# Order of TensorE, ScalarE and VectorE around the softmax of the first attention, with modulation chunks 7 to 9 in columns of the banks of chunks 5 and 6

## The edit

- Chunks 7, 8 and 9 go to free columns of banks 3, 2 and 3. Chunk 7 follows chunks 5 and 6 with no wait, and chunk 8 waits for `take(5)` alone.
- VectorE normalises the three parts of the probabilities one after the other; `take(6)` to `take(9)` stand after its copy of `PT[:, 2]` and wait for chunk 9.
- TensorE transposes the first four heads when they are ready, then runs the first half of chunk 9, the other four heads, the second half of chunk 9, and `S0`.
- The copy of `PT[:, 0]` moves from VectorE to ScalarE. The gated retention is transposed into banks 4 and 5 instead of 2 and 3.
- The first projection product waits for its own half of `w_out`, not for both halves.
- Semaphores that counted one event each become steps of `att_a` (signalled by ScalarE) and `att_v` (signalled by VectorE), and `pt_a` counts ScalarE's copies of `PT`; where they stand and what they order is as before.

```diff
...
 KN_BANK = (7, 4)
-ADA_BANK = {4: 1, 5: 2, 6: 3, 7: 2, 8: 3, 9: 0, 10: 4, 11: 5}
+ADA_BANK = {4: 1, 5: 2, 6: 3, 7: 3, 8: 2, 9: 3, 10: 4, 11: 5}
+ADA_COLS = {c: slice(0, P) for c in range(4, 12)} | {7: slice(P, 2 * P), 8: slice(P, 2 * P), 9: slice(2 * P, 3 * P)}
...
@@ -2163,20 +2164,20 @@
                                       start=(k == 0), stop=(k == KD - 1))
                         last.then_inc(S.yh if t == 0 else S.used, 1)
 
-            def ada(c):
-
-
-
+            def ada(c, k0=0, k1=KD):
 
                 n = ada_chunk(c)
-                landed_wait(pe, n)
+                if k0 == 0:
+                    landed_wait(pe, n)
                 w = ring_at(n).rearrange("p (k m q j) -> p k q m j", k=KD, m=4, q=4)
-                for k in range(KD):
+                for k in range(k0, k1):
                     for q in range(4):
-                        last = mm(psum[32 * q:32 * q + 32, ADA_BANK[c], 0:P].rearrange("p (m j) -> p m j", m=4),
+                        last = mm(psum[32 * q:32 * q + 32, ADA_BANK[c], ADA_COLS[c]]
+                                  .rearrange("p (m j) -> p m j", m=4),
                                   csil[:, k:k + 1].broadcast_to([P, 32]), w[:, k, q],
                                   start=(k == 0), stop=(k == KD - 1))
-                last.then_inc(S.used, 1)
+                if k1 == KD:
+                    last.then_inc(S.used, 1)
 
             pe.wait_ge(S.in_cst, 32)
...
@@ -2324,36 +2325,42 @@
                           start=True, stop=True)
             last.then_inc(S.sc, 1)
 
-            pe.wait_ge(S.ro_n, 1)
+            pe.wait_ge(S.att_a, 5)
             ada(5)
             ada(6)
+            ada(7)
             pe.wait_ge(S.mod_ev, 2)
-            ada(7)
-
-            for part in range(2):
-                pe.wait_ge(S.sm, part + 1)
+            ada(8)
+
+            def turn_heads(part):
+
                 for k in range(2):
                     for h in range(4 * part, 4 * part + 4):
                         last = nc.tensor.transpose(psum[:, 4 + 2 * k + part, (h % 4) * P:(h % 4 + 1) * P],
                                                    Sb[:, h, k * P:(k + 1) * P], C("ident"))
-            last.then_inc(S.p_tr, 1)
-            pe.wait_ge(S.mod_ev, 3)
-            ada(8)
+                return last
+
+            pe.wait_ge(S.sm, 1)
+            turn_heads(0)
+            ada(9, 0, 4)
+            pe.wait_ge(S.sm, 2)
+            turn_heads(1).then_inc(S.p_tr, 1)
+            ada(9, 4, KD)
             pe.wait_ge(S.sm, 3)
             for h in range(MH):
                 last = nc.tensor.transpose(psum[:, h // 4, (h % 4) * P:(h % 4 + 1) * P], S0[:, h, :], C("ident"))
             last.then_inc(S.p_tr, 1)
 
             pe.wait_ge(S.gated, 1)
-            pe.wait_ge(S.mod_ev, 5)
+            pe.wait_ge(S.pt_a, 1)
             for a in range(4):
                 for t in range(T):
-                    last = nc.tensor.transpose(psum[:, 2 + a // 2, (a % 2) * NT + t * P:(a % 2) * NT + (t + 1) * P],
+                    last = nc.tensor.transpose(psum[:, 4 + a // 2, (a % 2) * NT + t * P:(a % 2) * NT + (t + 1) * P],
                                                ro[:, t, a * P:(a + 1) * P], C("ident"))
             last.then_inc(S.rg_mm, 1)
 
-            pe.wait_ge(S.p_ev, 3)
-            ada(9)
+            pe.wait_ge(S.p_ev, 1)
+            pe.wait_ge(S.pt_a, 2)
             for h in range(MH):
                 r = slice(64 * (h % 2), 64 * (h % 2) + 64)
                 i = h // 2
@@ -2366,16 +2373,18 @@
             def gate_rows(i, first, bank):
 
                 pe.wait_ge(S.mod2, i + 1)
+                if i == 0:
+                    pe.wait_ge(S.mod_ev, 6)
                 for k in range(KD):
                     last = mm(psum[:, bank + k // 4, (k % 4) * P:(k % 4 + 1) * P],
                               modc[:, first + k:first + k + 1].broadcast_to([P, P]), C("ident"), start=True, stop=True)
                 last.then_inc(S.gt_mm, 1)
 
-            for half in range(2):
-                landed_wait(pe, AT["w_out"] + half)
-            pe.wait_ge(S.g_ev, 1)
+            pe.wait_ge(S.att_a, 6)
             for t in range(T):
                 for half in range(2):
+                    if t == 0:
+                        landed_wait(pe, AT["w_out"] + half)
                     w = ring_at(AT["w_out"] + half).rearrange("p (k n) -> p k n", k=KD)
                     for k in (4, 5, 6, 7, 0, 1, 2, 3):
...
-            nc.scalar.copy(PT[:, 1, :, :], psum[:, 4:6, :].rearrange("p a b -> p (a b)")).then_inc(S.p_ev, 1)
+            nc.scalar.copy(PT[:, 1, :, :], psum[:, 4:6, :].rearrange("p a b -> p (a b)")).then_inc(S.pt_a, 1)
+            act.wait_ge(S.p_tr, 2)
+            nc.scalar.copy(PT[:, 0, :, :], psum[:, 0:2, :].rearrange("p a b -> p (a b)")).then_inc(S.pt_a, 1)
             act.wait_ge(S.rg_mm, 2)
-            nc.scalar.copy(mixT[:, 4:8, :], psum[:, 2:4, :].rearrange("p a b -> p (a b)")).then_inc(S.g_ev, 1)
+            nc.scalar.copy(mixT[:, 4:8, :], psum[:, 4:6, :].rearrange("p a b -> p (a b)")).then_inc(S.att_a, 1)
             act.wait_ge(S.pv_mm, 1)
             nc.scalar.copy(mixT[:, 0:2, :], b_(6)).then_inc(S.mix_ev, 1)
...
@@ -2701,10 +2712,10 @@
 
             def take(c):
 
-                dve.wait_ge(S.used, ada_chunk(c) + 1)
+                dve.wait_ge(S.used, ada_chunk(9 if c == 6 else c) + 1)
                 if c > 4:
                     dve.wait_ge(S.mod_ev, c - 4)
-                link(v.tensor_tensor(diag, psum[:, ADA_BANK[c], 0:P].rearrange("p (m j) -> p m j", m=4),
+                link(v.tensor_tensor(diag, psum[:, ADA_BANK[c], ADA_COLS[c]].rearrange("p (m j) -> p m j", m=4),
                                      C("eye32").unsqueeze(1).broadcast_to([P, 4, 32]), ALU.mult))
                 last = v.tensor_reduce(modc[:, 4 * c:4 * c + 4], diag, AX, ALU.add)
...
@@ -2798,18 +2809,14 @@
             dve.wait_ge(S.mod_ev, 2)
             v.tensor_tensor(modc[:, 16:24], modc[:, 16:24], V("b_ada", 16, 24), ALU.add).then_inc(S.mod2, 1)
             normal(1, Sb, slice(0, 4), slice(8, 12), NT)
-            take(6)
             normal(2, Sb, slice(4, 8), slice(12, 16), NT)
             normal(3, S0, slice(0, 8), slice(0, 8), P)
-            take(7)
             dve.wait_ge(S.p_tr, 1)
             v.tensor_copy(PT[:, 2, :, :], psum[:, 6:8, :].rearrange("p a (b c) -> p (a b) c", c=P)).then_inc(S.p_ev, 1)
-            take(8)
-            dve.wait_ge(S.p_tr, 2)
-            v.tensor_copy(PT[:, 0, :, :], psum[:, 0:2, :].rearrange("p a (b c) -> p (a b) c", c=P)).then_inc(S.p_ev, 1)
+            for c in range(6, 10):
+                take(c)
             dve.wait_ge(S.pv_mm, 1)
             v.tensor_copy(mixT[:, 2:4, :], b_(7).rearrange("p (a b) -> p a b", a=2)).then_inc(S.mix_ev, 1)
-            take(9)
...
```

More of the change, by code:

```diff
@@ L196, in build @@
             in_pos in_mla hT0 silu_c xn xn_tr affine hT mod1 mod2 pj_mm pj_ev_a pj_ev_v
[L197 to L200, removed]
+            qn_tr uq_mm rot_tr knope kn_ev sc sm ex nm
+            p_tr p_ev pv_mm mix_ev rqk_tr rqkT rs_mm sT ret rg_mm uq_ev cb_mm ro_mm
+            rg_s gated gt_mm gtB ff_mm ff_rl ff_sq ff_st y2_mm out_done dve act pool
+            ln_s ln_v in_meta meta_v meta_s meta_n hk in_dn g2_mm g2_ev conv cvs
             ba_mm ba_ev sq nsq nr nrmd side_ev br_mm mg mgd z1 zc afv zl zk zm za zw zo zov lg_mm cmb
@@ L203, in build @@
             gram ab rd_mm rd_v rd_a u_mm uv landed8 s_mm sv vn_mm vn_v o_mm o_v os orv on on_tr
-            mod_ev flag sel xg xgv sct yv yh idx hrow xr0 landed9 perm entries
+            mod_ev pt_a flag sel xg xgv sct yv yh idx hrow xr0 landed9 perm entries att_a att_v
             """.split()
@@ L2105, in _ @@
             pool.wait_ge(S.in_mla, 48)
-            pool.wait_ge(S.ro_n, 1)
+            pool.wait_ge(S.att_a, 5)
             g = gnB[:, 0:1, :].broadcast_to([P, T, 512])
@@ L2224, in _ @@
             last.then_inc(S.rqk_tr, 1)
-            pe.wait_ge(S.qn, 1)
+            pe.wait_ge(S.att_v, 1)
             for a in range(3):
@@ L2255, in _ @@
             last.then_inc(S.rg_mm, 1)
-            pe.wait_ge(S.qnT, 1)
+            pe.wait_ge(S.att_v, 2)
             pe.wait_ge(S.in_mla, 48)
@@ L2260, in _ @@
                 if i == 2:
-                    pe.wait_ge(S.meta_h, 1)
+                    pe.wait_ge(S.att_a, 2)
                 if i == 3:
@@ L2272, in _ @@
                 elif i == 1:
-                    pe.wait_ge(S.rS, 1)
+                    pe.wait_ge(S.att_a, 3)
                 else:
@@ L2300, in _ @@
                 last.then_inc(S.knope, 1)
-            pe.wait_ge(S.rot, 1)
+            pe.wait_ge(S.att_v, 3)
             pe.wait_ge(S.uq_ev, 4)
@@ L2312, in _ @@
             ada(4)
-            pe.wait_ge(S.rotT_v, 1)
-            pe.wait_ge(S.rotT_a, 1)
+            pe.wait_ge(S.att_v, 4)
+            pe.wait_ge(S.att_a, 4)
             for part in range(2):
@@ L2519, in _ @@
```

(24 more changed lines are left out.)

## The computation

```python
def first_block(x, c, ...):
    x = layer_norm(x, ln_in_g, ln_in_b)
    c_act = jax.nn.silu(c)
    mod = c_act @ w_ada[l] + b_ada[l]
    sh1, sc1, gt1, sh2, sc2, gt2 = [m[:, None, :] for m in jnp.split(mod, 6, axis=-1)]
    h = x * (1.0 + sc1) + sh1
    proj = h @ w_in[l]
    q_c, kv_c, k_r, r_q, r_k, r_v, r_g = jnp.split(proj, IN_OFFSETS, axis=-1)
    a = mla_mixer(...)          # two query blocks of 128, 8 heads; softmax, then p @ v
    r = retention_mixer(...)
    y = jnp.concatenate([a, r], axis=-1) @ w_out[l]
    x = layer_norm(ALPHA * x + gt1 * y, ln1_g[l], ln1_b[l])
    h = x * (1.0 + sc2) + sh2
    f = jnp.square(jax.nn.relu(h @ w_ff1[l])) @ w_ff2[l]
    return layer_norm(ALPHA * x + gt2 * f, ln2_g[l], ln2_b[l])
```

## Baseline

| what | value |
|---|---|
| time before, median of 3 runs | 919.72 us (918.04 to 920.28) |
| the profiled execution: its own time | 917.63 us |
| the profiled execution: span in the profile | 915.8 us |
| TensorE busy | 876.0 us (96% of the span) |
| VectorE busy | 360.9 us (39%) |
| ScalarE busy | 176.7 us (19%) |
| GpSimd busy | 90.9 us (10%) |
| chain that ended last: TensorE, VectorE, DMA, ScalarE | 79%, 7%, 6%, 2% of the span |
| DMA over the span | 218.40 MB, mean 238 GB/s |

### One profiled run, no edit

How to read it: one execution, slowest core, us unless ns; L and a number is a source line. 1 busy time by engine, 2 the same in 40 slices (tenths; PEclk the granted TensorE clock), 3 DMA queues, 4 the chain that set the end, 5 groups by cost and what they waited for, 6 DMA issues and landing times.

```text
span 915.8 us, 11949 instructions
## 1 busy us (share of the span) xinstructions
PE 876.0 (96%) x4900; PEld 543.7 (59%) x4900; DVE 360.9 (39%) x834; ACT 176.7 (19%) x364; POOL 90.9 (10%) x90
## 2 busy tenths in 40 slices
PE   6999899999999999999999999999999999999984
PEld 3446756766667764688878878577455333333331
DVE  5646816433223338464276311662255111101014
ACT  4126612100000000421341211350021111101001
POOL 0045303301011110300000000000020000000000
PEclk9999999999999999999999999999999999999999
DMA  9998857543334446034253123102988999999993
GB/s 371 430 420 307 325 233 299 207 183 150 129 129 161 193 193 240 1 103 172 92 200 151 31 82 111 74 8 92 379 355 299 371 403 425 418 423 422 420 414 121
DMA packets 24669, 218.40 MB, mean 238 GB/s; under 512 B 3657, under 2 KB 3937, under 8 KB 10018
## 3 DMA queue, kind: packets, MB, share of 16 engines
q1 hardware_dynamic: 21330, 205.76, 56.4%
q0 software_dynamic: 3280, 11.82, 3.5%
HBM read 218.75 MB, written 2.10 MB: 241 GB/s over the span
## 4 chain that ended last, share of the span: by engine, by line
PE 79%; DVE 7%; DMA 6%; SPq 3%; ACT 2%; issue 2%; DVEq 0%; POOLq 0%; ACTq 0%
PE psum L2402 12%; PE psum L2424 9%; PE psum L524 8%; PE psum L477 6%; PE psum L1428 6%; PE psum L2190 4%; DMA scr<-in_gates 4%; PE psum L2383 3%; PE psum L2162 3%; PE psum L786 3%; PE psum L1483 3%; PE psum L1452 3%; DMA ring<-in_stream 2%; PE psum L2134 2%; PE psum L604 2%
## 5 line engine op out<-in xcount | busy, mean ns | idle before, releaser
L2402 PE MATMUL psum<-hT,ring 128*128 128x256 f32 x512 | 115.4, 379 | 1.1 <-issue 1.1
L2402 PEld LDWEIGHTS psum<-hT,ring 128*128 128x128 f32 x512 | 97.1, 190 | 26.7 <-issue 14.2
L524 PE MATMUL psum<-hT,ring 128*128 128x272 f32 (+2 forms) x320 | 72.7, 388 | 0.0
L524 PEld LDWEIGHTS psum<-hT,ring 128*128 128x128 f32 x320 | 60.6, 190 | 11.3 <-issue 0.4
L477 PE MATMUL psum<-hT,ring 128*128 128x256 f32 x256 | 59.8, 391 | 0.0
L2424 PE MATMUL psum<-scr 128*128 128x512 f32 x128 | 59.5, 592 | 0.0
L2863 DVE TENSOR_TENSOR scr<-ring 128x512 f32<-128x512 f32 x16 | 11.1, 692 | 121.6 <-PE psum L2424 121.6
L1428 PE MATMUL psum<-ring,hT 128*32 128x512 f32 (+1 forms) x240 | 56.7, 594 | 2.1 <-DMA scr<-in_gates 2.0
L2190 PE MATMUL psum<-ring,hT 128*128 128x512 f32 (+1 forms) x128 | 53.1, 574 | 2.2 <-ACT hT L2495 2.1
L477 PEld LDWEIGHTS psum<-hT,ring 128*128 128x128 f32 x256 | 48.9, 194 | 7.3 <-issue 0.2
L1428 PE MATMUL psum<-scr,hT 128*64 128x512 f32 (+1 forms) x192 | 51.8, 615 | 1.1 <-issue 1.1
(11 more groups left out here) (562 smaller groups left out, 1252.1 us busy)
## 6 DMA issues: line engine op xcount, KB each, us to landing
ring<-in_stream SPq DMA_DIRECT2D x54, 2048.0 KB, 10.2
ring<-in_gates SPq DMA_DIRECT2D x9, 2048.0 KB, 22.7
ring<-in_downs SPq DMA_DIRECT2D x14, 1024.0 KB, 21.1
scr<-in_gates SPq DMA_DIRECT2D x6, 2048.0 KB, 26.0
scr<-in_gates SPq DMA_DIRECT2D x8, 1024.0 KB, 25.1
scr<-in_downs SPq DMA_DIRECT2D x8, 1024.0 KB, 15.9
scr<-in_stream SPq DMA_DIRECT2D x3, 2048.0 KB, 18.9
rowB<-in_rows POOLq DMA_DIRECT2D x5, 1024.0 KB, 12.2
```

The source lines that it names most:

```text
L524: last = mm(psum[:, g % 4, cols], w[:, k, m * P:(m + 1) * P], hT[:, k, cols], start=(k == 0), stop=(k == KD - 1))
L2402: last = mm(psum[:, f if f < 4 else 0, 0:NT], w[:, k, m * P:(m + 1) * P], hT[:, k, META:L2], start=(k == 0), stop=(k == KD - 1))
```

## Measured

The edit hardly moved the run time (-0.34%).

| what | before | changed |
|---|---|---|
| time, median | 918.32 us (917.51 to 920.28, 6 runs) | 915.38 us (913.38 to 916.17, 6 runs) |
| ratio to before | | 0.9966, 95% interval 0.9953 to 0.9979 |
| the profiled execution: its own time | 917.63 us | 915.25 us |
| the profiled execution: span | 915.8 us | 913.4 us |

The change makes the kernel faster by 2.9 us, with an interval of 1.9 to 4.3 us.

The account below looks back on a forecast made before the run. The prediction took a chain through VectorE's normalisation and copy and TensorE's transposes and chunks to set the product's start. Starting it at 112.2 instead of 114.97 us gave 919.7 - 2.7 = 917.0 us, range 915.5 to 918.8.

Parts of the forecast that it names:

- the base of the sum: Time of the old kernel, taken as 919.7 us, from which the saving of 2.7 us was subtracted to give 917.0 us.
- the forecast saving of 2.7 us: Start of the product with the values: at 112.2 us instead of 114.97, 2.7 us earlier.
- The range's lower edge: Fastest whole-kernel time in the predicted range of 915.5 to 918.8 us: 915.5 us.
- TensorE's order behind the extraction: TensorE from chunk 8 at 104.29 us through turns, half chunks and S0 transposes; after ScalarE's copy the product starts at 112.2.
- the turns of heads and half chunks: TensorE after chunk 8: two turns of 8 transposes, half of chunk 9 behind each, about 0.9 us each, 106.2 to 109.9.
- the extractions on VectorE are hidden: VectorE's extractions of chunks 6 to 9 end near 113 us, before the product with the values does.
- the output projection's weights have landed in time: Output projection wants its weights near 115.2 us; both transfers, at 426 GB/s, should have landed by about 112.
- The rival in which earlier transfers hold it up: Two more 2 MB transfers delay the projection's weights to 121.5 us: 923.2 us; slower by over 0.3% had chance 0.05.
- the gain passes to the end: After the product, work is bound by TensorE or starts from its progress, so the whole 2.7 us reaches the kernel's end.

## Afterwards

### Why the prediction came out as it did

**The main cause.** The kernel became faster because TensorE, which has the most to do between the extraction of modulation chunk 5 and the product of the softmax with the values, has one chunk less to do there: chunk 7 now runs in time in which TensorE used to wait for VectorE. That stretch was 10.62 us and is 8.23 us in the changed kernel, 8.24 us in a second profile of it. With chunk 7 alone put back behind the extraction it was 9.98 us, so this step is 1.75 of the 2.39 us. Taken one at a time, the other steps are small. Chunk 9 taken off the end of the stretch is 0.16 us: put back whole, behind the copies, it gave 8.39 us. The extractions' new place is worth nothing by itself: with those of chunks 6 and 7 back at their old places among VectorE's normalisations the stretch was 8.23 us. The remaining 0.5 us were not tried singly; by the two chains the copy of `PT[:, 0]` on ScalarE, 1.02 us instead of 1.24 on VectorE, is 0.2 us of it.

**The step that failed is the base of the sum, "919.7 - 2.7 = 917.0 us".** The prediction subtracted its saving from the median of three runs, 919.72 us. Six runs of the same old kernel have a median of 918.32 us, and two later sets of 35 and 17 runs 917.87 and 917.84 us. The base was 1.4 to 1.9 us too high, over half of the 2.39 us that the stretch gained. From 918.32 us the forecast saving of 2.7 us would have given 915.6 us, and the saving that the profile shows, 2.39 us, 915.9 us; 915.38 us was measured. The range's lower edge, 915.5 us, was set 1.5 us below a sum with this base, and it left too little room for how single runs of one kernel differ: the changed kernel's six runs lie between 913.38 and 916.17 us. On which side of the edge the median falls is partly luck: a second set of 12 runs of the changed kernel has 916.51 us, inside the range.

**The forecast of TensorE's order behind the extraction was right in its mechanism and 0.3 us short.** From chunk 8's start at 104.29 us to the product at 112.2 us it allowed 7.9 us, and 8.23 us came. The term that was mis-sized is the turns of heads and half chunks: they were put at 0.9 us each, and the chain shows 1.01 to 1.02 us for each of the four.

**That the extractions on VectorE are hidden** held: with two of them moved back the stretch stayed at 8.23 us.

**That the output projection's weights have landed in time** held: in the changed kernel's chain the projection's first matmul stands directly behind the last of the product, at 117.97 us. The rival in which earlier transfers hold it up did not occur.

**That the gain passes to the end** held as far as the traces can follow it, and it could not have been read from the spans of the first two profiles alone. There the changed kernel began the stretch 2.37 us later, nearly all of it lost in its input projection, the old kernel lost 1.69 us at 549 us, and the spans still differ by 2.4 us. Both losses belong to the execution: a second profile of the old kernel also ends its input projection at 70.9 us instead of 68.4, and a second profile of the changed kernel ends it at 69.5 us instead of 70.8; the loss at 549 us is not in the second profile of the old kernel. What lies between is the same in all eight profiles. From the start of the product to the first matmul of the router, which chooses the experts in the second block, it is 553.4 to 553.5 us in five of them. In the other three it is 555.2 us, and each of these met one later stretch at TensorE's lower clock level: the old kernel at 549 us, the changed kernel's second profile at 367 us, and the kernel with three more multiplications at 375 us. So what the product gains or loses at its start arrives whole at the router. Behind it the program takes 244.7 to 246.3 us, in no order that follows the change. With three more multiplications of a chunk's size ahead of the product the stretch grew by 8.55 us over the changed kernel's 8.23, and the median by 8.60 us, from 916.51 to 925.11 us: a loss at this place reaches the end.

**What stays open.** The same two kernels differ by 2.9 us (1.9 to 4.3) in the first measurement and by 1.4 us (0.6 to 2.1) in the second; 2.0 us fits both, and the 2.39 us of the stretch lie 0.3 us outside the second. With chunk 7 put back the kernel should have lost 1.75 us against the changed one and its median was 0.2 us lower (916.28 beside 916.51 us). The two kernels' profiles show where it went in one execution of each: with chunk 7 put back the product started 1.95 us later (115.56 beside 113.61 us), and then the changed kernel alone lost 1.69 us to the lower level at 367 us, so that the first matmuls of the router stand only 0.2 us apart (669.0 and 668.8 us). Whether the other runs of the two went the same way is not shown. Their mean granted clock, 0.9928 with chunk 7 put back and 0.9913 without, does not decide it: in the two profiles it is 0.991 and 0.992, the other way round. The 0.64 us that the stretch gains over the old kernel with chunk 7 put back lie just inside the interval of that kernel's measured gain, 0.5 to 2.7 us, so it may be chance.

### What to carry to other kernels

When one engine has idle time ahead of a wait and the same engine's work sets the end behind it, look for work that waits only because of where its result is put: a free column range in another PSUM bank moved 1.95 us of matmuls across the wait. Count what the bounding engine has to do from the event that releases it, since work on the other engines in that stretch may be moved for nothing. For a gain of 0.3%, compare the stretch in the trace, which repeats to 0.01 us where the clock is full, and take the base from as many runs as the result will have.

### What the runs showed of the hardware

- Idle time may cost twice. In one of two executions of the old kernel, TensorE was granted a mean clock of 0.59 from 106.6 to 110.1 us, right behind its idle 2.38 us; chunk 7 took 3.17 instead of 1.95 us, and the stretch 11.57 instead of 10.62 us. With an idle time of 0.64 to 0.67 us none of five profiles (the changed kernel twice, extractions moved back, chunk 9 moved back, three more multiplications) showed it. The old kernel's other execution (idle for 2.39 us) and the one with chunk 7 put back (2.37 us) did not show it either, so it is a risk and not a rule of this stretch, and that the idle time brought it on is not shown. The lower level also came without idle time: in the first execution of the old kernel TensorE was busy for 9.80 of 9.80 us, mostly with small matmuls, before it was granted 0.52 from 549.8 to 553.3 us.
- Some of the stretches at the lower of TensorE's two levels (1.2 and 2.4 GHz) differ between executions of the same code: 549 us in one of the old kernel, 107 us in another, 367 us in one of the changed kernel. The ones at 549 and 367 us cost 1.69 us each (16 matmuls in 5.34 instead of 3.65 us, and in 8.80 instead of 7.11 us). The Trainium skill, page "TensorE: Matmul & The Clock Gate", Part 1, section "What's actually happening", says that the monitor behind the clock runs freely and does not begin anew with a kernel; the profiles here agree with that.
- At the start of the program the clock column can miss the lower level. From 15 to 21 us it reads 1.00 in four of the eight profiles, and in three of these four matmuls of the input projection took up to 1192 or 1193 ns instead of 592; in the other four it reads 0.72. The durations show the lower level in either case. The projection ended at 68.4 us in the one profile without such slow matmuls, and between 69.3 and 70.9 us in the others.
- In a run of 192 equal small matmuls TensorE stopped for 2.76 us after 133 of them, with nothing in the profile that it waited for, and the DMA engines' share at 1.01:

```profile
117.30:120.10 2.80, 0.04 (x5) 0.02 (x3) 0.00 (x0) 0.00 (x0) 0.00 (x0) 1.00 1.01 421
```

One packet of instructions (0.02 MB) was moved in this time. What TensorE waited for is not shown.
